# Splitting gate and up weights of a mixture of experts by one wide pair of instructions

### What does this kernel compute?

```python
def swiglu(t, w_gate, w_up, w_down):
    return (jax.nn.silu(t @ w_gate) * (t @ w_up)) @ w_down

def moe_swiglu(t, router, w_gate, w_up, w_down):      # D_MODEL 1024, D_EXPERT 3584, 8 experts
    logits = (t @ router).astype(jnp.float32)
    top_logits, top_idx = lax.top_k(logits, TOP_K)
    gates = jax.nn.softmax(top_logits, axis=-1)
    combine = jnp.sum(jax.nn.one_hot(top_idx, N_EXPERTS, dtype=jnp.float32) * gates[..., None], axis=1)
    out = jnp.zeros_like(t)
    for e in range(N_EXPERTS):
        out = out + combine[:, e:e + 1].astype(t.dtype) * swiglu(t, w_gate[e], w_up[e], w_down[e])
    return out
```

### What was edited?

The split of gate and up of a step becomes one copy of 4096 columns on ScalarE, behind both loads, and one subtraction of 4096 columns on VectorE, behind that copy. Each counts two on its semaphore, so the counts that others wait for are as before. On ScalarE the pair's copy stands where the copy of up stood (at j == 6 behind the one-hot), on VectorE the pair's subtraction where that of up stood (at j == 1 behind the expert's output). The split of down is as before.

```diff
@@ -469,6 +469,11 @@
             k = 2 * (q % PAIRS) * SLOT + a
             return ring[:, k:k + SLOT], pair_low[q % PAIRS][:, a:a + SLOT], pair_high[q % 2][:, a:a + SLOT]
 
+        def moe_pair_place(q):
+
+            k = 2 * (q % PAIRS) * SLOT
+            return ring[:, k:k + 2 * SLOT], pair_low[q % PAIRS][:, :], pair_high[q % 2][:, :]
+
         def moe_landing(kind, q):
 
             if kind == "down":
@@ -1316,13 +1321,22 @@
                 ex0, steps0 = act.snap(ps * E), act.snap(ps * QN)
                 turns0 = {n: act.snap(ps * (16 * n)) for n in sorted({moe_landing(*x)[2] for x in moe_order})}
 
-                def moe_hi(kind, q):
-
-                    landing, n, each = moe_landing(kind, q)
-                    raw_, _, high_ = moe_place(kind, q)
+                def moe_down_hi(q):
+
+                    landing, n, each = moe_landing("down", q)
+                    raw_, _, high_ = moe_place("down", q)
                     act.wait_ge(landing, turns0[each] + 16 * n)
-                    act.wait_ge(S["moe_down" if kind == "down" else "moe_gu"], steps0 + (QN + q - 1))
+                    act.wait_ge(S["moe_down"], steps0 + (QN + q - 1))
                     a_(high_, raw_, ACT.Copy).then_inc(moe_high_ready, 1)
+
+                def moe_pair_hi(q):
+
+                    raw_, _, high_ = moe_pair_place(q)
+                    for kind in ("gate", "up"):
+                        landing, n, each = moe_landing(kind, q)
+                        act.wait_ge(landing, turns0[each] + 16 * n)
+                    act.wait_ge(S["moe_gu"], steps0 + (QN + q - 1))
+                    a_(high_, raw_, ACT.Copy).then_inc(moe_high_ready, 2)
 
                 def gathered(e):
 
@@ -1342,8 +1356,8 @@
                     for o in range(2):
                         a_(yhi[:, o * 512:(o + 1) * 512], banks[4 + o][:, :], ACT.Copy, scale=gslot[:, 0:1]).then_inc(S["moe_yhi"], 1)
 
-                for x in moe_order[:FIRST]:
-                    moe_hi(*x)
+                moe_pair_hi(0)
+                moe_pair_hi(1)
                 gathered(0)
                 for q in range(QN):
                     e, j = divmod(q, MOE_STEPS)
@@ -1351,20 +1365,18 @@
                     a_(sigb[q % 2][:, 0:T], banks[q % 2][:, 0:T], ACT.Silu).then_inc(S["moe_sig"], 1)
                     if q >= 1:
                         hidden_high(q - 1)
-                        moe_hi("down", q - 1)
+                        moe_down_hi(q - 1)
                     if e and j == 1:
                         expert_out(e - 1)
-                    if q + 2 < QN:
-                        moe_hi("gate", q + 2)
                     if j == 6:
                         act.wait_ge(S["moe_gt"], ex0 + (e + 1))
                         a_(gslot[:, 0:1], banks[2][:, T:T + 1], ACT.Copy).then_inc(S["moe_act"], 1)
                         a_(ohT[:, :], banks[2][:, 0:T], ACT.Copy).then_inc(S["moe_ohT"], 1)
                     if q + 2 < QN:
-                        moe_hi("up", q + 2)
+                        moe_pair_hi(q + 2)
                     if j == 8 and e + 1 < E:
                         gathered(e + 1)
-                moe_hi("down", QN - 1)
+                moe_down_hi(QN - 1)
                 hidden_high(QN - 1)
                 expert_out(E - 1)
 
@@ -1890,11 +1902,17 @@
                     ts(oh[:, 0, :], C("slot_iota"), cur[:, 0:1], None, ALU.is_equal).then_inc(S["moe_vec"], 1)
                     ts(oh[:, 1, :], C("slot_iota"), cur[:, 1:2], None, ALU.is_equal).then_inc(S["onehot"], 1)
 
-                def moe_lo(kind, q):
-
-                    raw_, low_, high_ = moe_place(kind, q)
-                    dve.wait_ge(moe_high_ready, slots0 + (moe_at[kind, q] + 1))
+                def moe_down_lo(q):
+
+                    raw_, low_, high_ = moe_place("down", q)
+                    dve.wait_ge(moe_high_ready, slots0 + (moe_at["down", q] + 1))
                     tt(low_, raw_, high_.bitcast(F32), ALU.subtract).then_inc(moe_split, 1)
+
+                def moe_pair_lo(q):
+
+                    raw_, low_, high_ = moe_pair_place(q)
+                    dve.wait_ge(moe_high_ready, slots0 + (moe_at["up", q] + 1))
+                    tt(low_, raw_, high_.bitcast(F32), ALU.subtract).then_inc(moe_split, 2)
 
                 def gathered(e):
 
@@ -1930,21 +1948,19 @@
                             .then_inc(S["moe_add"], 1)
 
                 choose(0)
-                for x in moe_order[:FIRST]:
-                    moe_lo(*x)
+                moe_pair_lo(0)
+                moe_pair_lo(1)
                 gathered(0)
                 for q in range(QN):
                     e, j = divmod(q, MOE_STEPS)
                     hidden(q)
                     if q >= 1:
                         hidden_low(q - 1)
-                        moe_lo("down", q - 1)
-                    if q + 2 < QN:
-                        moe_lo("gate", q + 2)
+                        moe_down_lo(q - 1)
                     if e and j == 1:
                         expert_out(e - 1)
                     if q + 2 < QN:
-                        moe_lo("up", q + 2)
+                        moe_pair_lo(q + 2)
                     if e and j == 3:
                         add(e - 1, (0, 1))
                     if e and j == 4:
@@ -1953,7 +1969,7 @@
                         choose(e + 1)
                     if j == 8 and e + 1 < E:
                         gathered(e + 1)
-                moe_lo("down", QN - 1)
+                moe_down_lo(QN - 1)
                 hidden_low(QN - 1)
                 expert_out(E - 1)
                 add(E - 1, range(4))
```

### What does the profiler show before the change?

The page is one execution under the profiler, slowest core; times in us unless marked ns, Lnnn a source line. Parts: engine busy times, 40 slices in busy tenths (PEclk is TensorE's granted clock), DMA queues, the critical chain, the costliest instruction groups (busy, mean ns, idle before and its releaser), DMA issues.

```text
span 2179.3 us, 27729 instructions
## 1 busy us (share of the span) xinstructions
PE 1906.8 (87%) x11147; PEld 1653.9 (76%) x11148; DVE 1465.7 (67%) x1455; ACT 1125.7 (52%) x1153; POOL 32.9 (2%) x84
## 2 busy tenths in 40 slices
PE   5846857999897789999999999999999984987987
PEld 5735757999795768788787878888787864877876
DVE  3468554444546378888888888888888864655653
ACT  3341123333345267766667676676667643543542
POOL 0010000000002000000000000000000000010010
PEclk9978988999999899999999999999999996999998
DMA  7200013455340278988888898888888872323321
GB/s 284 78 0 1 1 39 116 167 182 186 112 166 1 100 277 338 363 351 343 346 338 350 336 361 351 343 345 338 354 331 341 350 300 101 135 100 110 136 97 39
DMA packets 64062, 469.18 MB, mean 215 GB/s; under 512 B 7232, under 2 KB 7360, under 8 KB 7360
## 3 DMA queue, kind: packets, MB, share of 16 engines
q1 hardware_dynamic: 63936, 467.41, 55.2%
HBM read 466.33 MB, written 1.05 MB: 214 GB/s over the span
## 4 chain that ended last, share of the span: by engine, by line
PE 80%; DVE 10%; ACT 5%; issue 3%; DMA 1%; POOL 0%; SPq 0%; ACTq 0%; DVEq 0%
PE bank L487 78%; PE bank L497 2%; DVE split_ring L1509 1%; DMA weight_ring<-w_dram 1%; DVE squares L1495 1%; ACT split_ring L1102 1%; ACT arena L1102 1%; ACT moe_pair_high L1102 1%; DVE ycat L1493 1%; ACT late_high L1102 1%; DVE expert_out_low L1922 0%; ACT squares L1102 0%; DVE moe_pair_low L1897 0%; DVE operand_low L1516 0%; DVE arena L1755 0%
## 5 line engine op out<-in xcount | busy, mean ns | idle before, releaser
L1897 DVE TENSOR_TENSOR moe_pair_low<-weight_ring,moe_pair_high 128x2048 fp32r<-128x2048 f32 x224 | 504.3, 2285 | 17.8 <-ACT moe_pair_high L1102 17.5
L487 PE MATMUL bank<-operand_high,split_ring 128*128 128x256 f32 x2032 | 401.8, 290 | 44.8 <-DVE operand_low L1516 40.5
L1102 ACT ACTIVATE arena<-bank 128x256 f32<-128x256 f32 (+3 forms) x265 | 123.1, 470 | 615.0 <-PE bank L487 581.6
L1102 ACT ACTIVATE moe_pair_high<-weight_ring 128x2048 fp32r<-128x2048 f32 x224 | 423.7, 1916 | 26.4 <-DMA weight_ring<-w_dram 25.6
L487 PEld LDWEIGHTS bank<-operand_high,split_ring 128*128 128x128 f32 x2032 | 335.9, 198 | 48.7 <-issue 44.0
L487 PE MATMUL bank<-moe_pair_high,operand_high 128*128 128x512 f32 x896 | 356.0, 397 | 8.3 <-DVE operand_low L1904 7.3
L1509 DVE TENSOR_TENSOR split_ring<-weight_ring,split_ring 128x2048 fp32r<-128x2048 f32 x80 | 183.2, 2292 | 262.4 <-ACT split_ring L1102 262.2
L487 PE MATMUL bank<-moe_pair_high,operand_low 128*128 128x512 f32 x896 | 353.3, 394 | 0.0
L487 PE MATMUL bank<-moe_pair_low,operand_high 128*128 128x512 f32 x896 | 351.7, 393 | 0.0
L487 PE MATMUL bank<-operand_low,split_ring 128*128 128x256 f32 x928 | 268.4, 289 | 0.0
L1102 ACT ACTIVATE split_ring<-weight_ring 128x2048 fp32r<-128x2048 f32 x80 | 152.5, 1909 | 175.3 <-PE bank L487 164.7
(11 more groups left out here) (263 smaller groups left out, 2603.8 us busy)
## 6 DMA issues: line engine op xcount, KB each, us to landing
weight_ring<-w_dram SPq DMA_DIRECT2D x382, 1024.0 KB, 6.9
arena<-w_dram SPq DMA_DIRECT2D x56, 1024.0 KB, 4.8
parameters<-param_dram SPq DMA_DIRECT2D x1, 2896.5 KB, 23.2
constants<-const_dram SPq DMA_DIRECT2D x1, 2788.0 KB, 16.8
hT<-x_dram SPq DMA_DIRECT2D x1, 1024.0 KB, 4.8
out_dram<-squares SPq DMA_DIRECT2D x1, 1024.0 KB, 3.9
constants<-const_dram SPq DMA_DIRECT2D x1, 128.0 KB, 4.7
parameters<-param_dram SPq DMA_DIRECT2D x1, 54.5 KB, 4.4
```

The costliest lines, as they stand in the source:

```text
L487: return pe.matmul(out, lhsT, rhs, start=start, stop=stop, skip_group_check=True)
L1102: return act.activation(out, in_, f, **kw)
L1897: tt(low_, raw_, high_.bitcast(F32), ALU.subtract).then_inc(moe_split, 1)
```

### What were the times without the change?

| | before |
|---|---|
| median of 3 runs | 2183.08 us (2178.79 to 2183.30) |
| profiled execution, its own time | 2181.1 us |
| its span in the trace | 2179.3 us |
| TensorE matmul (PE) busy | 1906.8 us, 87% |
| TensorE weight load (PEld) busy | 1653.9 us, 76% |
| VectorE (DVE) busy | 1465.7 us, 67% |
| ScalarE (ACT) busy | 1125.7 us, 52% |
| mean granted clock of TensorE | 0.943 |
| chain that ended last | PE 80%, DVE 10%, ACT 5%, issue 3%, DMA 1% |
| read from memory | 466.33 MB, 214 GB/s over the span |

### Faster or slower?

Run time went up by 2.9%.

The changed kernel takes 2245.39 us (median of 4 runs, 2239.52 to 2250.93) against 2183.19 us for the kernel before: a ratio of 1.0288, 95% interval 1.0255 to 1.0321. It is 62 us slower. The profiled execution, the slowest of the four, has a span of 2249.1 us, 70 us over that of the profiled execution before.

A forecast was written before the change was run, and what follows sets the result against it. TensorE was taken to bound the kernel; 19 us for plain steps, 5 us behind the one-hot and 1.7 us of fill, less 3 us, gave +22 us at most, taken as +17 us: 2200 us, range 2184 to 2222 us.

The forecast's parts named there:

- TensorE sets the pace: Mixture of experts: a plain step is 8.6 us; VectorE's and ScalarE's time counts only through when a pair is split.
- the change removes little work: Pair's split: copies go from 3.77 us together to about 3.7 us, subtractions of 2285 ns each to one of about 4.45 us.
- a pair is ready 8.15 us after the landing in place of 4.2 us: Split of gate and up: added latency, counted from up's landing; in the step shown TensorE waits 1.45 us.
- this goes round a loop of three steps over the loads: Expert loads: TensorE's progress issues the loads, so a delay of the pair goes round a loop of three steps.
- 0.3 us for each of 64 plain steps, 19 us: Plain steps of the experts: assumed loss from late pairs, 0.3 us for each of some 64 steps, 19 us.
- the eight steps whose pair is split behind the one-hot: Steps in which the pair's copy waits behind the one-hot on ScalarE: 5 us lost.
- the fill: Fill, a separate term beside the plain steps: 1.7 us lost.
- +22 us at most: Sum of the losses less 3 us back; taken as +17 us because longer steps hide some of it.
- slower steps let the loads catch up: Loop over the loads: slower steps give the loads time to catch up; no size of its own.
- the earlier subtraction of the expert's output gives back 3 us: VectorE: the expert's output is subtracted earlier, 3 us back; in the faster case a 1 us TensorE stall goes eight times.
- The way to the other side: If loads mostly land before the pair's copy would start, no plain step waits: 2176 us; chance of faster 0.07.

### Why was the prediction wrong in size and right in direction?

The main cause of the outcome is the wide copy: with the changed order and a wide copy alone, the subtraction left in two halves, the kernel took 2245.8 us, as with the full change (2245.4 us); with the same order and four instructions of 2048 columns it took 2172.8 us. The copy of the pair can't start before the up slot has landed, and no subtraction can start before the whole copy has ended, so a pair is ready 3.6 + 4.4 = 8.1 us after the landing in place of 1.9 + 2.3 = 4.2 us. That delay runs in a loop of three steps, because TensorE's progress is what asks for the next slots.

The five forms of the split, in the same new order, say it in one table (the times to ready are worked out from durations of the traces: 1.92 and 1.80 us for two narrow copies or 3.63 for a wide one, 4.49 us for two narrow subtractions or 4.43 for a wide one, each half starting as soon as its input is there):

| form | kernel | ready after up landed, us | ready after the copies began, us |
|---|---|---|---|
| four narrow | 2172.8 us | 4.2 | 6.4 or a little more |
| four narrow, behind both loads | 2185.9 us | 6.4 | 6.4 |
| wide subtraction | 2196.8 us | 6.4 | 8.2 |
| wide copy | 2245.8 us | 8.1 | 8.1 |
| both wide | 2245.4 us | 8.1 | 8.1 |

The later a pair is ready, the longer the kernel, and more than in proportion. The two rows at the end are alike although one has a subtraction more, so it is the latency and not the width of the subtraction. For the copy the same is argued and not shown alone: no run made a pair ready after 8.1 us with narrow instructions only. It rests on the duration of the wide copy, which is less than that of two narrow ones (3.63 against 3.72 us), and on the order of the loads, which gave back 30 us with the wide copy in place.

Point by point, as the prediction put it:

- That TensorE sets the pace and the rest counts only through the moment of the split: right for the kernel before, whose chain in 800 us of the stage is 90.6% matmuls of one line. It ceased to hold after, where they are 46.9% of the chain.
- That the change removes little work: right. Against two narrow instructions back to back the copy fell from 3.72 to 3.63 us, the subtraction from 4.49 to 4.43 us. The Trainium skill, page "Perfetto Trace Analysis", section "Optimizing Scalar/DVE Operations", gives about 60 ns (VectorE) and 93 ns (ScalarE) of fixed cost for each instruction on SBUF. The traces agree: one instruction less saved 65 and 90 ns. The same section says that where these engines aren't saturated but cause bubbles on others, "breaking up instructions may allow work to be completed sooner"; the runs agree: the two engines were busy for 67% and 52% of the span before, and with the subtraction left in two halves, joining the copies alone cost 73 us (2172.8 to 2245.8 us).
- That a pair is ready 8.15 us after the landing in place of 4.2 us: right. In one step of the trace after whose load was late, the copy began at 1316.98, 0.16 us after the landing, and the pair was ready at 1325.14, 8.16 us later.
- That this goes round a loop of three steps over the loads: right in kind. With gate and up asked for ahead of down, and nothing else changed, 30 us of the loss came back.
- **The step that failed is the size of the wait: 0.3 us for each of 64 plain steps, 19 us, a figure taken without working it out.** In the traces the stage of the experts lost 62.7 us over 112 steps. It was not spread evenly. Of the 111 intervals from one Silu to the next 52 grew by more than 0.15 us, by 1.3 us on average; 53 kept their length within that, and six fell, by 4.7 us together. The term that was mis-sized is the loop: the prediction put no number on the time from asking for a slot to its landing, and in the turn read from the trace it is 10.24 us. With that one turn takes 28.3 us against 25.8 us for three plain steps, 0.8 us for each step in which it binds. TensorE's idle time grew by 42.5 us, and by an estimate some 9 us more are the ends of these waits.
- A second, smaller term was missing, the clock. In seven places of the stage the granted clock was 0.50 for 3.4 us after a wait of TensorE of 2.28 us or more; in one of them 24 matmuls took 7.40 us in place of 5.76. Counted over the stage this is an estimate of 11 of the 62.7 us.
- The terms beside it: the eight steps whose pair is split behind the one-hot grew by 5.0 us together in the trace, where 5 us were put, though the trace doesn't say how much of that is due to the one-hot. The first matmul on a pair came 3.5 us later (774.83 in place of 771.35), where 1.7 us were put for the fill; between traces that start also moved by 2.5 us with narrow instructions alone, so no run isolates this term. The terms add up to 22.7 us, a little over the "+22 us at most".
- That slower steps let the loads catch up: not so far. ScalarE waited for a load of gate or up 46 times before, 25.6 us in total, with 224 copies; after, it waited 85 times, 142.5 us, with 112 copies.
- That the earlier subtraction of the expert's output gives back 3 us, or 1 us for each of eight stalls: too low. These stalls were 12.9 us in the trace before, 1.6 us each. With the new order alone, all of it narrow, the kernel was 10 us faster than before (2172.8 us, ratio 0.9955). The full change hides that gain: the two wide instructions cost 73 us and the order gave 10.
- The way to the other side, that loads mostly land before the copy would start: refuted by the same 85 waits.

Two checks say that the clock is the small part. Executions with a like mean granted clock are as far apart as the medians: one of the changed kernel at 0.941 took 2242.5 us, two of the kernel before at 0.941 took 2180.7 and 2181.4 us. And with four narrow instructions behind both loads, where a trace shows waits of TensorE for pairs (14.4 us) and no stretch at 0.50 between 780 and 1780 us, four executions at a mean clock of 0.943 took 2182.4 to 2188.5 us, against 2170.9 and 2172.8 us for two at 0.942 with each copy behind its own load. What stays open is the exact division, since no run held the clock up, and whether the slow matmuls delayed the next loads as well. Open too is why gate and up asked for early left 34 us of cost to the two wide instructions.

### What carries over to other kernels?

Joining two instructions of a pipeline saves a fixed cost of some tens of ns each, but it makes the joined one wait for the later input and makes its reader wait for the whole; before joining, add up the time from the last load to the last reader for both forms, and compare it with the slack of the slowest step. If the reader's progress also starts the next load, write out the whole loop with the load's time in it and divide by the number of buffers: where it comes out above the bottleneck's own step, the excess is lost in each turn in which the loop binds. Here that was not every turn: 0.8 us a step for all 112 steps would be about 90 us, and 62.7 us were lost. Moving an instruction that unblocks TensorE ahead of one with slack was worth 10 us here, and joining hid it.

### What did the runs show of the hardware?

- A short wait of TensorE can cost more than its length. After 2.80 us in which its weight loads stood idle, the granted clock went from 1.00 to 0.50 (2.4 to 1.2 GHz) about 1.3 us after work had begun again, and stayed there for 3.4 us, in which a weight load took 0.33 us in place of 0.19. It doesn't always: of eleven waits of 2.2 us or more in the stage seven were followed by such a stretch, and after one of 2.67 us the clock stayed at 1.00.
- More busy time for the same matmuls is not always slower matmuls. The stage had 20.2 us more of it, of which the granted clock accounts for about 11 us, an estimate; a matmul's record of 0.39 us overlaps the next one, 0.23 us later, and every wait breaks that overlap.
- One instruction of 4096 columns costs what two of 2048 cost back to back, less one fixed cost: 4425 ns against 4.49 us on VectorE, 3629 ns against 3.72 us on ScalarE. These wide instructions were not slower for each column; what they cost lies in when they may start and when they end.
